# Handing over from the last mixer step to the feed-forward tiles in a trunk-layer kernel on eight cores

## What was changed

Halo rows and the first statistics move into the last mixer step through the join tables. The halo's bank is evacuated, and its edge terms are formed, in three pieces. The turn holds pairs 0 to 10, between the units of run LAST, in a new order. The sync engine loads small constants early (their tiles lie elsewhere now), row blocks ahead of slabs, and slabs 4 to 10 behind the loads of row blocks. The waits that protect shared buffers are stated one by one for the early accumulators, products and h2T blocks. Hunks that only rename or relocate are left out.

```diff
+LAST, PREV, UP0 = NSUB - 1, NSUB - 2, 11
 PE_JOIN = {("v", 0, 0): [("GT", 0, 0)], ("v", 0, 1): [("GT", 0, 1)], ("qb", 0, 0): [("S", 0, 0), ("GT", 0, 2)], ("qb", 0, 1): [("S", 0, 1), ("GT", 0, 3)],
-           ("D", 0, 0): [("S", 0, 2)], ("q", 0, 0): [("S", 0, 3)]}
+           ("D", 0, 0): [("S", 0, 2)], ("q", 0, 0): [("S", 0, 3)],
+           ("ga", LAST, 0): [("fxT", -1, 0)]}
 ACT_JOIN = {("z", 0, 0): [("GT", 0, 0)], ("v", 0, 1): [("S", 0, 0)], ("qb", 0, 0): [("GT", 0, 2), ("S", 0, 1)], ("qb", 0, 1): [("S", 0, 2)],
-            ("D", 0, 0): [("S", 0, 3)]}
+            ("D", 0, 0): [("S", 0, 3)],
+            ("sc", PREV, 2): [("fln", -1, 0)], ("gb", LAST, 0): [("fxT", -1, 0)], ("r", LAST, 1): [("fln", 0, 0)], ("y", PREV, 0): [("fln", 0, 1)]}
 DVE_JOIN = {("xT", 0, 0): [("Gb", 0, 0), ("Gb", 0, 1)], ("kv", 0, 0): [("Gb", 0, 2)], ("z", 0, 0): [("GT", 0, 1), ("Gb", 0, 3)],
-            ("qb", 0, 0): [("GT", 0, 3)]}
-POOL_JOIN = {("qb", 0, 1): [("wo", 0, kc) for kc in range(4)], ("D", 0, 0): [("wo", 0, kc) for kc in range(4, 8)]}
+            ("qb", 0, 0): [("GT", 0, 3)],
+            ("sc", PREV, 1): [("fmod", 0, 0), ("fst", -1, 0)], ("pt", PREV, 1): [("fst", 0, 0)]}
+POOL_JOIN = {("qb", 0, 1): [("wo", 0, kc) for kc in range(4)], ("D", 0, 0): [("wo", 0, kc) for kc in range(4, 8)],
+             ("kv", LAST, 0): [("finit", 0, 0), ("fst", -1, 0)], ("D", LAST, 0): [("fst", 0, 0)]}
...
-LAST, PREV = NSUB - 1, NSUB - 2
-PE_TURN = [("kqT", LAST, 0), ("sc", LAST, 0), ("wo", PREV, 0), ("A", LAST, 0), ("wo", PREV, 1), ("sc", LAST, 1), ("fxT", -1, 0), ("sc", LAST, 2),
-           ("o", LAST, 0), ("fhalo", 0, 0), ("fxT", 0, 0), ("pt", LAST, 0), ("fhalo", 0, 1), ("sc", LAST, 3), ("fxT", 0, 1), ("pv", LAST, 0), ("fxT", 0, 2),
-           ("fhalo", 0, 2), ("pt", LAST, 1), ("fxT", 0, 3), ("pv", LAST, 1), ("fup", 0, 0), ("fup", 0, 1), ("y", LAST, 0), ("fup", 0, 2), ("wo", LAST, 0),
-           ("wo", LAST, 1), ("fup", 0, 3), ("fup", 0, 4)]
-ACT_TURN = [("kqT", LAST, 0), ("sc", LAST, 0), ("fln", -1, 0), ("sc", LAST, 1), ("ln1", PREV, 0), ("fln", 0, 0), ("sc", LAST, 2), ("fxT", -1, 0),
-            ("o", LAST, 0), ("fxT", 0, 0), ("sc", LAST, 3), ("fln", 0, 1), ("fln", 0, 2), ("fxT", 0, 2), ("fln", 0, 3), ("fup", 0, 0), ("fup", 0, 1),
-            ("y", LAST, 0), ("fup", 0, 2), ("fup", 0, 3), ("ln1", LAST, 0), ("fup", 0, 4)]
-DVE_TURN = [("ga", LAST, 1), ("fst", -1, 0), ("sc", LAST, 0), ("wo", PREV, 0), ("A", LAST, 0), ("wo", PREV, 1), ("sc", LAST, 1), ("ln1", PREV, 0),
-            ("fmod", 0, 0), ("fst", 0, 0), ("sc", LAST, 2), ("pt", LAST, 0), ("sc", LAST, 3), ("o", LAST, 0), ("fst", 0, 1), ("pv", LAST, 0), ("fxT", 0, 1),
-            ("fst", 0, 2), ("pt", LAST, 1), ("fst", 0, 3), ("fxT", 0, 3), ("pv", LAST, 1), ("fhalo", 0, 2), ("fedge", 0, 0), ("fup", 0, 0), ("fup", 0, 1),
-            ("fup", 0, 2), ("wo", LAST, 0), ("wo", LAST, 1), ("ln1", LAST, 0), ("fup", 0, 3), ("fup", 0, 4)]
-POOL_TURN = [("ga", LAST, 1), ("finit", 0, 0), ("fst", -1, 0), ("ln1", PREV, 0), ("fst", 0, 0), ("fst", 0, 1), ("fst", 0, 2), ("fst", 0, 3), ("y", LAST, 0),
-             ("fup", 0, 0), ("fup", 0, 1), ("fup", 0, 2), ("fup", 0, 3), ("ln1", LAST, 0), ("fup", 0, 4)]
+PE_TURN = [("sc", LAST, 0), ("kqT", LAST, 0), ("wo", PREV, 0), ("fxT", 0, 0), ("fxT", 0, 1), ("A", LAST, 0), ("sc", LAST, 1), ("sc", LAST, 2),
+           ("fhalo", 0, 0), ("o", LAST, 0), ("fxT", 0, 2), ("pt", LAST, 0), ("fxT", 0, 3), ("wo", PREV, 1), ("sc", LAST, 3), ("fup", 0, 0), ("fup", 0, 1),
+           ("pv", LAST, 0), ("fup", 0, 2), ("fup", 0, 3), ("pt", LAST, 1), ("fup", 0, 4), ("pv", LAST, 1), ("fhalo", 0, 1), ("fup", 0, 5), ("fup", 0, 6),
+           ("y", LAST, 0), ("wo", LAST, 0), ("fup", 0, 7), ("wo", LAST, 1), ("fup", 0, 8), ("fup", 0, 9), ("fhalo", 0, 2), ("fup", 0, 10)]
+ACT_TURN = [("kqT", LAST, 0), ("fxT", 0, 0), ("sc", LAST, 0), ("fln", 0, 2), ("sc", LAST, 1), ("sc", LAST, 2), ("fln", 0, 3), ("fxT", 0, 2), ("o", LAST, 0),
+            ("fup", 0, 0), ("sc", LAST, 3), ("fup", 0, 1), ("fup", 0, 2), ("fup", 0, 3), ("fup", 0, 4), ("ln1", PREV, 0), ("fup", 0, 5), ("y", LAST, 0),
+            ("fup", 0, 6), ("fup", 0, 7), ("fup", 0, 8), ("fup", 0, 9), ("ln1", LAST, 0), ("fup", 0, 10)]
+DVE_TURN = [("fst", 0, 1), ("sc", LAST, 0), ("wo", PREV, 0), ("fst", 0, 2), ("A", LAST, 0), ("ga", LAST, 1), ("fst", 0, 3), ("sc", LAST, 1), ("sc", LAST, 2),
+            ("fxT", 0, 1), ("fhalo", 0, 0), ("pt", LAST, 0), ("fedge", 0, 0), ("fxT", 0, 3), ("wo", PREV, 1), ("sc", LAST, 3), ("o", LAST, 0), ("fup", 0, 0),
+            ("pv", LAST, 0), ("fup", 0, 1), ("fup", 0, 2), ("pt", LAST, 1), ("fup", 0, 3), ("ln1", PREV, 0), ("fup", 0, 4), ("fhalo", 0, 1), ("pv", LAST, 1),
+            ("fup", 0, 5), ("fup", 0, 6), ("wo", LAST, 0), ("fedge", 0, 1), ("fup", 0, 7), ("wo", LAST, 1), ("ln1", LAST, 0), ("fup", 0, 8), ("fup", 0, 9),
+            ("fhalo", 0, 2), ("fedge", 0, 2), ("fup", 0, 10)]
+POOL_TURN = [("fst", 0, 1), ("ga", LAST, 1), ("fst", 0, 2), ("fst", 0, 3), ("fup", 0, 0), ("fup", 0, 1), ("fup", 0, 2), ("fup", 0, 3), ("ln1", PREV, 0),
+             ("fup", 0, 4), ("y", LAST, 0), ("fup", 0, 5), ("fup", 0, 6), ("fup", 0, 7), ("fup", 0, 8), ("ln1", LAST, 0), ("fup", 0, 9), ("fup", 0, 10)]
...
-        for p in range(0 if i else 5, 22):
+        for p in range(0 if i else UP0, 22):
...
-        xn3 = [r3.put("xn3_%d" % i, [128, D], BF16) for i in range(2)]
+        xn3 = [r3.put("xn3_%d" % i, [128, D], BF16) for i in (1, 0)][::-1]
...
             def load_xa(i, s):
                 k = lidx3[("ln", i, s)]
-                if k >= 2:
-                    sy.wait_ge(a_xn.sem, a_xn.of(*ln3s[k - 2][1:]))
+                if k == 1 or k >= 3:
+                    sy.wait_ge(a_xn.sem, a_xn.of(*ln3s[max(k - 2, 0)][1:]))
                 r0 = 128 + i * 512 + s * 128 if i >= 0 else 0
-                if k < 2:
-
-                    t = (NSUB - 4, NSUB - 3)[k]
+                if k in (0, 2):
+
+                    t = (NSUB - 4, NSUB - 3)[k // 2]
                     sy.wait_ge(d_xo[xslot(t)].sem, d_xo[xslot(t)].of(t))
                 sy.wait_ge(d_xo[xslot(r0 // 128)].sem, d_xo[xslot(r0 // 128)].of(r0 // 128))
-                sy.dma_start(out=xas[k % 2][:, :], in_=s_x1[r0:r0 + 128, :]).then_inc(d_xa[k % 2].sem, d_xa[k % 2].landed(i, s))
+                sy.dma_start(out=xas[s % 2][:, :], in_=s_x1[r0:r0 + 128, :]).then_inc(d_xa[s % 2].sem, d_xa[s % 2].landed(i, s))
...
-            for s in range(2, NSUB):
-                if s == LAST:
-                    sy.wait_ge(d_cast_up.sem, d_cast_up.of(7))
-                    load_up(0, 3)
+            with nc.allow_non_contiguous_dma("1024 values"):
+                for v in range(2):
+                    sy.dma_start(out=mod3[:, v, :], in_=cols(s_rows[3 + v:4 + v, :])).then_inc(d_mod3.sem, d_mod3.landed(v))
+            sy.dma_start(out=flag3[:, :], in_=flag_d[:, :]).then_inc(d_c3.sem, d_c3.landed(0))
+            for s in range(2, LAST):
                 store_x1(s - 2)
                 if s + 2 < NSUB:
                     load_x(s + 2)
-            load_up(3, 5)
             load_xa(-1, 0)
+            sy.wait_ge(p_mix.sem, p_mix.of("z", LAST))
+            for n, (dst, src) in enumerate(((cw[:, :, :], cw_col_d.rearrange("p (a b) -> p a b", a=3)), (cb[:, :], cb_col_d[:, :]))):
+                sy.dma_start(out=dst, in_=src).then_inc(d_c3.sem, d_c3.landed(n + 1))
+            sy.wait_ge(d_cast_up.sem, d_cast_up.of(7))
             load_xa(0, 0)
-            sy.wait_ge(v_ropeq.sem, v_ropeq.of(LAST, 1))
-            sy.wait_ge(p_mix.sem, p_mix.of("z", LAST))
-            with nc.allow_non_contiguous_dma("1024 values"):
-                for v in range(2):
-                    sy.dma_start(out=mod3[:, v, :], in_=cols(s_rows[3 + v:4 + v, :])).then_inc(d_mod3.sem, d_mod3.landed(v))
-            for n, (dst, src) in enumerate(((cw[:, :, :], cw_col_d.rearrange("p (a b) -> p a b", a=3)), (cb[:, :], cb_col_d[:, :]), (flag3[:, :], flag_d[:, :]))):
-                sy.dma_start(out=dst, in_=src).then_inc(d_c3.sem, d_c3.landed(n))
-            load_up(5, 9)
+            load_up(0, 3)
+            store_x1(LAST - 2)
+            load_up(3, 4)
             load_xa(0, 1)
-            load_up(9, 10)
             load_xa(0, 2)
-            load_up(10, 11)
+            load_xa(0, 3)
+            load_up(4, 11)
+            load_xa(1, 0)
+            load_xa(1, 1)
             store_x1(PREV)
-            load_xa(0, 3)
             sy.wait_ge(d_cast_down.sem, d_cast_down.of(10))
             sy.wait_ge(p_mix.sem, p_mix.of("wo", LAST, 1))
             load_down(0)
             load_down(1)
             store_x1(LAST)
             load_down(2)
-            for n, (dst, src) in enumerate(((gate2[:, :], s_rows[5:6, :].partition_broadcast(128)), (ln3[:, 0, :], ln_rows_d[2:3, :].partition_broadcast(128)),
+            sy.dma_start(out=gate2[:, :], in_=s_rows[5:6, :].partition_broadcast(128)).then_inc(d_gate2.sem, d_gate2.landed())
```

(88 more changed lines are left out.)

## The program it belongs to

```python
h  = LN(x) * (1 + scale1) + shift1
q, k, v, r, lr, qb, kb, vb, gates = split(h @ w_in)           # 1024 -> 6416
y_a = rms_norm(gla_chunked(q, k, v, log_sigmoid(lr @ w_lr + b) / 16)) * silu(r)
y_b = swa_with_sinks(rope(qb), rope(kb), vb)                  # window 128, 16 heads
y  = sigmoid(g_a) * y_a + sigmoid(g_b) * y_b
x  = LN_1(ALPHA * x + gate1 * (y @ w_o))
h2 = LN(x) * (1 + scale2) + shift2
u  = conv_b + sum(conv_w[t] * shifted(h2 @ w_up, 2 - t) for t in range(3))   # 1024 -> 5632
f  = gelu(u_gate) * u_val
x  = LN_2(ALPHA * x + gate2 * (f @ w_down))                   # 2816 -> 1024
```

## The kernel as it stood

| | |
|---|---|
| time, median of 3 runs | 2584.5 us |
| time of the profiled execution | 2584.27 us |
| its span, slowest core (core 6) | 2582.7 us |
| spans of the eight cores | 2572.0 to 2582.7 us |
| granted clock of the cores, mean | 0.971 to 0.978 |
| PE busy | 2375.9 us, 92% |
| DVE, ACT, POOL busy | 1910.0, 1535.3, 1124.6 us |

### One profiled run, no edit

How to read it: one execution, slowest core, us unless ns; L and a number is a source line. 1 busy time by engine, 2 the same in 40 slices (tenths; PEclk the granted TensorE clock), 3 DMA queues, 4 the chain that set the end, 5 groups by cost and what they waited for, 6 DMA issues and landing times.

```text
span 2582.7 us, 50887 instructions; the slowest of 8 cores (2572.0 to 2582.7 us)
## 1 busy us (share of the span) xinstructions
PE 2375.9 (92%) x14486; PEld 1170.4 (45%) x14486; DVE 1910.0 (74%) x3840; ACT 1535.3 (59%) x3287; POOL 1124.6 (44%) x1538
## 2 busy tenths in 40 slices
PE   2888899999999999999999994799999999999998
PEld 1333444444454444455454443344444444444443
DVE  3567767677677777777777774588787878788786
ACT  1666656666666666666666663355554646455562
POOL 2222054344344344434434442346555555555554
PEclk9899999999999999999999996899999999999999
DMA  9996122443421122110000026222111110202111
GB/s 170 182 185 134 42 91 46 73 69 62 66 50 43 33 50 50 35 33 34 34 18 34 34 68 180 90 90 74 50 58 66 42 66 34 82 26 74 42 42 50
DMA packets 75826, 174.38 MB, mean 68 GB/s; under 512 B 7497, under 2 KB 44873, under 8 KB 74866
## 3 DMA queue, kind: packets, MB, share of 16 engines
q1 hardware_dynamic: 48562, 128.10, 15.0%
q0 software_dynamic: 26992, 43.03, 12.7%
HBM read 180.03 MB, written 51.40 MB: 90 GB/s over the span
## 4 chain that ended last, share of the span: by engine, by line
PE 67%; DVE 16%; issue 8%; ACT 5%; DMA 2%; DVEq 1%; POOL 1%; another core or an unknown queue 0%; ACTq 0%; POOLq 0%; SPq 0%
PE bank L1008 23%; PE bank L814 14%; PE bank L1020 11%; PE bank L968 4%; DVE stats L1429 3%; DVE negm L1576 2%; DVE mrow L1570 2%; DVE bank L1565 2%; DMA w_ga<-w_ada 2%; DVE PTp L1658 1%; PE bank L835 1%; ACT P L1041 1%; ACT hp L1041 1%; DVE U L1600 1%; PE bank L737 1%
## 5 line engine op out<-in xcount | busy, mean ns | idle before, releaser
L1008 PE MATMUL bank<-h2T,w_up 128*128 128x512 bf16 x2816 | 611.9, 380 | 8.7 <-DVE halo L1734 4.9
L1008 PEld LDWEIGHTS bank<-h2T,w_up 128*128 128x128 bf16 x2816 | 275.5, 98 | 343.2 <-issue 13.6
L1020 PE MATMUL bank<-w_down_sb,fbuf 128*128 128x512 bf16 x1408 | 307.6, 379 | 0.1
L1041 ACT ACTIVATE acc<-bank,cb,cw 128x512 f32<-128x512 f32 x352 | 273.0, 778 | 30.9 <-POOL fbuf L2006 29.6
L1762 DVE SCALAR_TENSOR_TENSOR acc<-bank,cw,acc 128x510 f32<-128x510 f32 x352 | 263.3, 748 | 37.0 <-DVE acc L1759 0.5
L1759 DVE SCALAR_TENSOR_TENSOR acc<-bank,cw,acc 128x511 f32<-128x511 f32 x352 | 261.2, 742 | 38.7 <-ACT acc L1041 32.2
L2006 POOL TENSOR_TENSOR fbuf<-acc,acc 128x512 bf16<-128x512 f32 x176 | 224.1, 1273 | 28.8 <-ACT acc L1041 24.9
L1862 POOL TENSOR_TENSOR rn<-mv,small 128x1 f32<-128x1 f32 x162 | 37.1, 229 | 403.4 <-DVE mv L1436 402.5
L1020 PEld LDWEIGHTS bank<-w_down_sb,fbuf 128*128 128x128 bf16 x1408 | 136.9, 98 | 161.4 <-issue 0.6
L1041 ACT ACTIVATE halo<-bank 128x2 f32<-128x2 f32 x352 | 60.1, 171 | 212.7 <-PE bank L1008 211.5
L2015 POOL TENSOR_TENSOR acc<-acc,edge 128x2 f32<-128x2 f32 x352 | 69.3, 197 | 229.0 <-DVE acc L1762 200.2
(11 more groups left out here) (254 smaller groups left out, 5034.3 us busy)
## 6 DMA issues: line engine op xcount, KB each, us to landing
xr<-x_main SPq DMA_DIRECT2D x33, 512.0 KB, 5.2
s_x<-xr SPq DMA_DIRECT2D x33, 512.0 KB, 4.3
xa<-s_x SPq DMA_DIRECT2D x33, 512.0 KB, 3.4
xb<-s_x SPq DMA_DIRECT2D x32, 512.0 KB, 3.3
xr<-x_pre SPq DMA_DIRECT2D x31, 512.0 KB, 8.1
out<-xb SPq DMA_DIRECT2D x30, 512.0 KB, 2.6
s_up<-w_up POOLq DMA_DIRECT2D x8, 1408.0 KB, 18.7
w_up<-s_up SPq DMA_DIRECT2D x11, 1024.0 KB, 9.6
```

What stands on the lines that cost most here:

```text
L1008: m = te.matmul(bk[:, :], lhsT=w_up[c // 4][:, kc, (c % 4) * 128:(c % 4 + 1) * 128], rhs=h2T[:, kc, :], start=(kc == 0), stop=(kc == KC - 1))
L1020: m = te.matmul(bk[:, :], lhsT=fbuf[:, kk, s * 128:(s + 1) * 128], rhs=w_down[:, kk, half * 512:(half + 1) * 512], start=(kk == 0), stop=( ...
L1041: ac.activation(out=out, in_=in_, func=func, **kw).then_inc(s.sem, s.up(*event))
```

## Expected

The prediction took a chain of small dependent steps, with TensorE mostly waiting, to bound the kernel at the turn. Its terms, 45 - 2 - 9 + 6 = 40 us, took 2584.5 to about 2545 us, range 2530 to 2563.

## Measured

Change in run time: -1.5%.

The changed kernel takes 2547.98 us, median of four runs (2545.50 to 2550.93); its ratio to the kernel before is 0.9848 (95% interval 0.9804 to 0.9893). That is 1.5% faster, clear of the noise and short of 2%. (Some executions of these kernels lose 55 to 385 us to a lower granted clock on one die, whatever the kernel; ratios and times here leave them out.)

The account below looks back on a forecast made before the run.

Parts of the forecast that it names:

- the gain stayed under 2%: Whole kernel: a time within 2% of the one before was given chance 0.84, faster by over 2% 0.14.
- The change takes the halo row and the first two rows' statistics out of this chain: Turn before pair 0: these units leave the chain of small dependent steps for the last mixer step; pair 0 45 us earlier.
- Last mixer step 2 us longer: Last mixer step: the extra ScalarE and VectorE passes stretch it by perhaps 2 us.
- Pair 0 about 27 us into the turn, set mostly by VectorE: Turn's opening to pair 0: mostly VectorE work, 16 us, 22 with smaller units, about 27 with waits; 45 us earlier.
- About 9 us of work moved behind pair 0, and some 6 us of stalls gone: Between pairs: TensorE gets about 9 us of moved work, while 6 of roughly 12 us of stalls and slow clock go.
- Rows or slabs late, 2595 us: Loads: seven slabs queue behind a row load waiting for ScalarE; late arrivals stall every in-order engine, giving 2595 us.
- Pair 0 within 18 us and over 2% (chance 0.14): Turn: pair 0 starts after 18 us and the stalls vanish, gain passes 52 us; faster by over 2% had chance 0.14.

## Looking back

### Where the prediction was right, and which steps of it failed

The time came out near the forecast: about 2545 us was said, in a range of 2530 to 2563, and 2548 measured, and the gain stayed under 2%, as said. The account of where the gain comes from failed, and part of the agreement is luck. The stretches below run on TensorE from the opening of the last mixer step to the opening of the turn, on to the first up pair (pair 0), and on to the first down product of tile 0. From the turn's opening to pair 0 the trace gained 48.3 us, where 45 was forecast; the last mixer step cost 6.2 and not 2; the way behind pair 0 cost 6.7 and not 3. That makes 35.4 us in place of 40.

**The main cause.** The gain comes in the main from the order of the row blocks inside the turn. Before, each engine's list made the blocks wait for each other and for units of the last runs: GpSimd's two output passes of run PREV (2.35 and 2.33 us) stood ahead of block 0's rsqrt, and blocks 1 to 3 went through VectorE, GpSimd, ScalarE and TensorE one every 10 us. With the blocks close, those passes behind them and the loads in their new order, but the halo row and first statistics in the turn, the halo whole ahead of pair 0 and the pairs behind the value products, the kernel took 2559 us (ratio 0.9909) and the stretch fell from 202.5 to 176.2 us: 26.4 of the change's 35.4 us. That run kept the new loads, the halo's evacuation in pieces and the waits stated one by one, so the 26.4 us hold what these are worth. What the order pays by itself was measured in the changed kernel: spreading only blocks 1 to 3 out again cost 21.3 us of the stretch, with no wait of VectorE for a row block and none of TensorE for a slab. That kernel took 2567.8 us, in a single run, but on all eight cores its stretch was 185.8 to 188.5 us, against 164.7 to 168.3. What GpSimd's two passes are worth apart from this was not tried. The remaining 9 us come from the rest together. Put back one at a time in the changed kernel, the halo pieces cost 14.4 us and the pairs between units 8.4; the parts overlap (21.3 + 14.4 + 8.4 + 0.4 is 44.5, not 35.4), so no part has a price of its own apart from the others.

**"The change takes the halo row and the first two rows' statistics out of this chain": this step failed as the cause.** The prediction named this first, and never the closing up of the blocks. With those units put back at the head of the turn, and the blocks still close, the kernel took 2548 us, as with them moved, though its loads of row blocks stood behind four slabs. The mixer step was 37.0 us instead of 43.1, the way from turn to pair 0 was 31.5 instead of 24.3, and the stretch to the down products differed by 0.4 us.

**Last mixer step 2 us longer: mis-sized.** It became 43.1 us from 36.9, 6.2 more. VectorE did a block's statistics (1.28 us) in the middle of the units that TensorE was waiting for, and TensorE's wait for the value products' evacuation grew from 0.49 to 2.12 us; with its other waits in the step it stood still for 4.8 us and not 1.3. The granted clock of the 10 us around that wait was 0.83, a mean of the two levels (1.00 for 2.4 GHz, 0.50 for 1.2), and eight 512-column products took 3.17 us instead of 1.89. Here are the lines, of the changed kernel:

```profile
1554.65 0.99 PE L957 MATMUL bank<-ident_bf,qtm 128*128 128x128 bf16 x8 [2.12 <-DVE tb L1702]
...
1555.54 3.17 PE L822 MATMUL bank<-w_ga,hT 128*128 128x512 bf16 x8
```

The Trainium skill, "TensorE: Matmul & The Clock Gate", Part 1 on the clock gate, says that idleness puts the array on 1.2 GHz and activity gives 2.4 GHz back; the trace agrees, with 0.50 in the empty stretches of the turn before and 1.00 in the stretches of the mixer step that TensorE fills.

**Pair 0 about 27 us into the turn, set mostly by VectorE: the time was right, the reason was not.** It came at 24.3 us. VectorE was busy for 17.5 of them, within the 16 to 22 that the prediction added up, but it also waited, and the chain of waits leaves it after block 1's statistics, 0.5 us into the turn. From there the chain goes by GpSimd's rsqrt and ScalarE's evacuation of block 0, and from 1575.84 us on by TensorE's own list, at a granted clock of 0.56 from 1580 to 1590 us:

```profile
1570.56 2.58 ACT h2T L1049 x7
...
1576.45 3.51 PE bank L1004 x128
...
1585.52 3.41 PE bank L976 x8
```

Step and turn together, 45 - 2 = 43 us were forecast and 42.1 measured: the short turn hid the longer step, and that agreement is luck.

**About 9 us of work moved behind pair 0, and some 6 us of stalls gone: the second half failed.** The moved work is near 8 us (halo pieces 2.60 + 1.12 and 2.54, transposes and value products about 1.5). But TensorE still waits 8.8 us between pair 0 and its steady run (3.80 of it for an accumulator, in front of halo piece 1), where before it was 7.6 us; only some of the slow clock has gone. So the way from pair 0 to the down products grew by 6.7 us, not by 3. This and the longer mixer step are what is missing from the 40 us forecast (35.4 in the traces, 36.5 by the medians), less the 3.3 us that the turn gained beyond the forecast.

**Rows or slabs late, 2595 us: did not happen, but the mechanism was there.** VectorE waited 6.53 us for block 1, until 1 us before TensorE opened the turn; the load of that block waited for a store that lay behind three slabs. The wait lay on the chain of waits, yet was not worth its length: with store and load ahead of the slabs the kernel took 2547 us, the same within the interval, since block 2's load then stood behind the slabs (3.9 us) and TensorE's wait reappeared there. Slabs 4 to 10 could come later without harm: in the kernel with blocks 1 to 3 spread out they were issued 22 us later, and no wait for them shows. Whether all loads ahead of all slabs would pay was not tried.

**Pair 0 within 18 us and over 2% (chance 0.14): no run reached it.**

### What to carry to other kernels

Where engines run fixed lists across a change of stage, look for the row-by-row chain first: where several independent blocks each wait for the last one's final pass, closing them up can be the larger part of the gain, as it was here (some 21 to 26 of 35 us), with no new overlap with the stage before. Then ask which engine the chain runs through, which need not be the busiest one. Moving such units into a step in which every engine is busy may only move the time; measure from a fixed point ahead of that step. When parts of a change are undone one by one, add the costs only after checking the sum against the whole.

### What the runs showed of the hardware

A small transfer pays for the large ones issued ahead of it. The changed kernel's store of 512 KB took 11.57 us behind three 1 MB slabs, where the median of such stores is 4.6 us. The chain of waits has it:

```profile
1546.68 11.57 DMA s_x<-xr
1558.38 5.58 DMA xa<-s_x
```

The Trainium skill, "DMA: Bandwidth & Descriptors", section on queues, rings and completion order, says that each DMA engine takes the descriptors of a ring in their order; the 11.57 us agree. With the slabs behind the store instead, the row load that waits for the store was issued 2.9 us after it (1544.85 and 1547.70), and not 11.7. Whether it was the order or the bandwidth shared with the slabs that held the store, these runs don't tell apart.

Issuing, too, takes time when the transfers ahead are large: seven slabs in a row kept the sync engine's queue at it for 20.72 us, about 3 us a slab and up to 4.63 us for one, where the shortest issue of a slab took 0.38 us. By my estimate from the 286 to 303 GB/s of the stretches from 1580 to 1600 us, 1 MB takes 3.5 to 3.7 us to move, so the queue issued not much faster than the slabs moved.
